# Outer convolution taps on VectorE, an earlier gate fold, and an own order for the last two tiles

## The diff under test

In blocks 0 to 4, TensorE multiplies only the middle three taps; VectorE adds taps 0 and 4 in two operations to a float32 tile `CV`, which ScalarE's SiLU reads. Later blocks keep five taps on TensorE. The first 24 `bdt` steps and the `fold` steps move from block 0 to between the first five tiles' steps, with their loads right after the first tile's. The end is written out as a list of its own: tiles 17 and 16 are scanned in another order against the output projections, and the last tile's statistics, scaling and store go by halves.

```diff
 def order():
+    folds = [[("bdt", 8 * n + cc) for n in range(3)] for cc in range(8)]
-    steps = [("xdma", x) for x in range(5)] + [("gdiag",), ("xstat", 0), ("grow", 0), ("grow", 1), ("xstat", 1)]
+    steps = [("xdma", x) for x in range(5)] + [("gdiag",), ("cd", 0), ("cd", 1), ("xstat", 0), ("grow", 0), ("grow", 1)]
+    steps += [s for f in folds[:5] for s in f] + [("xstat", 1), ("fold", 0), ("fold", 1)]
     for x in range(5):
-        steps += [s for _, e in x_list([x]) for s in e] + {1: [("wld", "mx", 1)], 2: [("wld", "mx", 2), ("wld", "mx", 3)]}.get(x, [])
+        steps += [s for _, e in x_list([x]) for s in e]
+        steps += {0: [("wld", "mx", 1)], 2: [("wld", "mx", 2), ("wld", "mx", 3)]}.get(x, [])
+        if x == 0:
+            steps += [s for f in folds[5:] for s in f]
+        if x < 3:
+            steps += [("fold", 2 * x + 2), ("fold", 2 * x + 3)]
+    steps += [("foldev",)]
     for b in range(5):
         tiles = x_list([x for x in range(4 * b + 5, 4 * b + 9) if x < 32])
-        tiles = [(2.5, [])] + tiles + [(0.5, [])] if b == 0 else tiles + [(1.5, [])]
+        tiles = [(6.0, [])] + tiles + [(0.5, [])] if b == 0 else tiles + [(1.5, [])]
 ...
-            steps += [("ldc", T - 1), ("ldqv", T - 1)]
+        steps += [("ldc", T - 1), ("ldqv", T - 1)]
+        if T == 17:
+            return steps + last_tiles(bulk)
 ...
-    steps += merged(fa_list(16) + [(3.0, [])], fb_list(18) + fb_list(17)) + [s for _, e in fb_list(16) for s in e]
 def fold_lists(b):
     if b == 0:
-        return [(0.3, [("bdt", i)]) for i in range(32)] + [(0.3, [("fold", cc)]) for cc in range(8)] + [(0.3, [("foldev",)])]
+        return [(1.0, [])] + [(0.3, [("bdt", i)]) for i in range(24, 32)]
+def last_tiles(bulk):
 ...
+    placed = [(0.0, [("ldx", 17), ("ldh", 16), ("ldct", 16)])]
+    for T, at in ((17, (0.1, 1.2, 2.8, 4.6, 5.8, 7.2, 8.4)), (16, (9.2, 10.0, 10.3, 11.8, 12.6, 13.0, 14.0))):
+        placed += [(t, e) for t, (_, e) in zip(at, scan_list(1, T))]
+    for T, at in ((18, (0.0, 0.2, 2.6, 2.7, 3.0, 6.3, 8.6)), (17, (9.0, 10.9, 13.4, 13.5, 14.0, 16.0, 18.2)),
+                  (16, (14.6, 16.8, 18.4, 18.5, 19.0, 21.5, 24.5))):
+        placed += [(t, e) for t, (_, e) in zip(at, fa_list(T))]
+    for T, at in ((19, (2.0, 7.0, 10.5, 12.2, 14.0)), (18, (19.5, 23.0, 27.0, 27.2, 29.0)), (17, (26.8, 30.4, 34.2, 34.4, 36.5))):
+        placed += [(t, e) for t, (_, e) in zip(at, fb_list(T))]
 ...
+    return [s for _, e in sorted(placed, key=lambda p: p[0]) for s in e]
 # SyncE
             if x >= 5:
+                sp.wait_ge("c_wmx2", 16)
 ...
-            if x == 4:
+            if x == 0:
                 e.dma_start(out=k.W4[:, :, :], in_=k.w4.rearrange("p (k q) -> p k q", q=4)).then_inc(s["c_w4"], 16)
 ...
 # VectorE
+        elif kind == "conv" and a[0] < 5:
+            b, cc = a
+            n = dve.plan.nth["conv", b, cc]
+            dve.after("pe", "conv", b, cc)
+            if n > 2:
+                dve.wait_ge("act_conv", n - 2)
+            e.scalar_tensor_tensor(out=k.CV[cc % 2][:], in0=k.MXT[b % 2][:, cc, 0:512], scalar=k.CW[:, cc * 5:cc * 5 + 1], in1=mm(dve, k, kind, *a)[:],
+                                   op0=ALU.mult, op1=ALU.add).then_inc(s["dve_conv1"], 1)
+            dve.wait_ge("dve_conv1", n)
+            e.scalar_tensor_tensor(out=k.CV[cc % 2][:], in0=k.MXT[b % 2][:, cc, 4:516], scalar=k.CW[:, cc * 5 + 4:cc * 5 + 5], in1=k.CV[cc % 2][:],
+                                   op0=ALU.mult, op1=ALU.add).then_inc(s["dve_conv"], 1)
 # ScalarE
-            act.after("pe", "conv", b, cc)
+            act.after("dve" if b < 5 else "pe", "conv", b, cc)
 ...
+            summed = k.CV[cc % 2] if b < 5 else mm(act, k, kind, *a)
 # TensorE
-            for j in range(5):
+            taps = range(1, 4) if b < 5 else range(5)
+            for j in taps:
 ...
             cc = a[0]
             pe.wait_ge("c_wg", 16)
-            pe.after("dve", "bdt", 31)
+            pe.after("dve", "bdt", 16 + cc)
```

More of the change, by code:

```diff
@@ L75, in a_list @@
         for cc in range(8):
-            out.append((2.0, [("cd", cc), ("mx", 0, cc), ("mxh", cc)]))
+            out.append((2.0, ([("cd", cc)] if cc >= 2 else []) + [("mx", 0, cc), ("mxh", cc)]))
             if cc >= 1:
@@ L256, in fa_list @@
 def fa_list(T):
-    return [(2.5, [("bn", T)]), (2.0, [("rs", T)]), (0.5, [("nm", T)]), (2.5, [("hn", T)]), (0.5, [("sct", T)]),
+    return [(2.5, [("bn", T)]), (2.0, [("rs", T)]), (0.5, [("nm", T)]), (2.5, [("hn", T)]), (2.8, [("sct", T)]),
             (1.5, [("hT", T), ("ymt", T)]), (5.0, [("ym", T)])]
@@ L263, in fb_list @@
             (1.0, [("outt", T), ("outst", T)])]
+def last_tiles(bulk):
+    pieces = [s for _, e in bulk for s in e]
+    assert sorted(pieces) == sorted([("px", 15, i) for i in range(2)] + [(n, 8, j) for n in ("pz", "band") for j in range(4)]), pieces
+    placed = [(0.0, [("ldx", 17), ("ldh", 16), ("ldct", 16)])]
[6 more added lines that the diff above has]
+        placed += [(t, e) for t, (_, e) in zip(at, fb_list(T))]
+    placed += [(14.1, [("ldx", 16)])]
+    placed += [(t, [("px", 15, i)]) for i, t in enumerate((0.3, 5.0))]
+    placed += [(t, [("pz", 8, j)]) for j, t in enumerate((10.3, 12.0, 14.2, 16.5))]
+    placed += [(t, [("band", 8, j)]) for j, t in enumerate((13.6, 16.0, 18.3, 18.8))]
+    placed += [(34.0, [("wo", 16, 0), ("oo", 16, 0)]), (37.0, [("osqh", 0), ("osh",)]), (37.5, [("wo", 16, 1), ("oo", 16, 1), ("osqh", 1), ("os", 16)])]
+    placed += [(40.0, [("outth", 0), ("outsth", 0), ("outth", 1), ("outsth", 1)])]
+    return [s for _, e in sorted(placed, key=lambda p: p[0]) for s in e]
 def fold_lists(b):
     if b == 0:
-        return [(0.3, [("bdt", i)]) for i in range(32)] + [(0.3, [("fold", cc)]) for cc in range(8)] + [(0.3, [("foldev",)])]
+        return [(1.0, [])] + [(0.3, [("bdt", i)]) for i in range(24, 32)]
     if b == 1:
@@ L293, in order @@
     steps += [("ldx", 30), ("ldx", 29)]
-    for T in range(31, 15, -1):
-        if T >= 17:
-            steps += [("ldc", T - 1), ("ldqv", T - 1)]
+    for T in range(31, 16, -1):
+        steps += [("ldc", T - 1), ("ldqv", T - 1)]
+        if T == 17:
+            return steps + last_tiles(bulk)
         if T == 30:
@@ L313, in order @@
         steps += merged(scan_list(1, T) + ([(6.0, [])] if T <= 17 else []), fa_list(T + 1) if T < 31 else [], fb_list(T + 2) if 16 < T < 30 else [], part)
-    steps += merged(fa_list(16) + [(3.0, [])], fb_list(18) + fb_list(17)) + [s for _, e in fb_list(16) for s in e]
-    return steps
 def mm_drain(st):
@@ L321, in mm_drain @@
     return {"grow": ("act", "grow"), "cT": ("act", "cTa") if kind == "cT" and st[1] % 2 else ("dve", "cTd"), "xT": ("dve", "uTd") if kind == "xT" and st[1] % 2 else ("act", "uTa"), "mx": ("act", "mx"),
-            "conv": ("act", "conv"), "q": ("dve", "q"), "gate": ("dve", "gb1"), "gc": ("act", "gx"), "vt": ("act", "vt"), "S": ("dve", "SR"), "px": ("act", "px"),
+            "conv": ("dve" if kind == "conv" and st[1] < 5 else "act", "conv"), "q": ("dve", "q"), "gate": ("dve", "gb1"), "gc": ("act", "gx"), "vt": ("act", "vt"), "S": ("dve", "SR"), "px": ("act", "px"),
             "pz": ("act", "pz"), "mz": ("act", "mz"), "band": ("dve", "band"), "hT": ("dve", "ymt"), "wo": ("dve", "oo"),
@@ L464, in build_program @@
     k.GF = fresh("gf", [128, 16, 8], F32)
+    k.LS = sb("ls", [128, 128], F32, at[0] - 512)
     k.GD = fresh("gd", [128, 16, 8], F32)
@@ L493, in build_program @@
     k.BMASK = sb("bmask", [128, 32, 4], F32, o_cb + 14336)
-    k.LS = sb("ls", [128, 128], F32, o_cb + 20288)
+    k.CV = [sb(f"cv{i}", [128, 512], F32, o_cb + 16384 + i * 2048) for i in range(2)]
     k.PWF = sb("pwf", [128, 8, 256], F32, o_cb)
@@ L561, in build_program @@
     for i in range(3):
-        nc.sync.wait_ge(sems[f"outst{i}"], 16 * len([T for T in range(16, 32) if T % 3 == i]))
+        nc.sync.wait_ge(sems[f"outst{i}"], 16 * len([T for T in range(16, 32) if T % 3 == i]) + (16 if i == 1 else 0))
     return nc
@@ L586, in sp_program @@
                 e.dma_start(out=k.WG[:, :, :], in_=k.wg.rearrange("p (k q) -> p k q", q=16)).then_inc(s["c_wg"], 16)
+            if x == 7:
                 e.dma_start(out=k.CST[:], in_=k.cst[:, 0:384]).then_inc(s["c_cst"], 16)
@@ L710, in sp_program @@
             e.dma_start(out=k.OO[T % 3][:], in_=k.xl[T * 128:(T + 1) * 128, :]).then_inc(s[f"ldx{T % 3}"], 16)
+        elif kind == "outsth":
+            half = a[0]
+            cols = slice(half * 512, (half + 1) * 512)
+            sp.after("dve", "outth", half)
+            e.dma_start(out=k.out[0:128, cols], in_=k.OO[1][:, cols]).then_inc(s["outst1"], 16)
         elif kind == "outst":
@@ L818, in pool_program @@
                 pool.after("pe", "conv", b - 2, 7)
+                if b - 2 < 5:
+                    pool.after("dve", "conv", b - 2, 7)
                 pool.after("pe", "gate", b - 2)
@@ L853, in pool_program @@
             if a[0] == "mx":
```

(43 more changed lines are left out.)

## The computation

```
u = rms_norm(x, norm_in_g)                       # x: (4, 4096, 1024)
pool_x, pool_z, m_x, m_z = split(u @ w_in)       # four times 1024 columns
y_pool = pool_mixer(pool_x) * silu(pool_z)
c = silu(conv(m_x, conv_w) + conv_b)             # 5 centred taps, each channel for itself
q, k, v = headwise(c, w_q), headwise(c, w_k), headwise(m_x, w_v)   # 4x4 blocks
gates = concat(q, k, v) @ w_gates                # both directions
h = mlstm(q, k, v, gates, forward) + mlstm(..., backward)          # 4 heads of 256, chunks of 128
y_m = (head_norm(h) * mh_norm_w + skip_w * c) * silu(m_z)
out = rms_norm(x + concat(y_pool, y_m) @ w_out, norm_out_g)
```

## Where the time went without the edit

| what | before |
|---|---|
| time, median of 3 runs | 825.48 us (824.87 to 828.02) |
| profiled execution: time, span | 828.28 us, 827.2 us |
| busy, whole span | TensorE 84%, VectorE 49%, ScalarE 47%, GpSimd 36% |
| 25 to 50 us: TensorE, VectorE busy; granted clock | 19.58, 13.42 us; 1.00 |
| 50 to 75 us | 21.33, 7.82 us; 0.71 |
| 75 to 100 us | 22.85, 6.36 us; 0.88 |
| 200 to 225 us | 24.57, 7.34 us; 1.00 |
| 275 to 300 us | 19.27, 16.67 us; 0.92 |
| 780 to 827 us | 27.09, 21.51 us; 0.83 |

### Its profile

The page is one execution under the profiler, slowest core; times in us unless marked ns, Lnnn a source line. Parts: engine busy times, 40 slices in busy tenths (PEclk is TensorE's granted clock), DMA queues, the critical chain, the costliest instruction groups (busy, mean ns, idle before and its releaser), DMA issues.

```text
span 827.2 us, 16295 instructions; the slowest of 8 cores (813.2 to 827.2 us)
## 1 busy us (share of the span) xinstructions
PE 697.2 (84%) x5260; PEld 434.5 (53%) x5260; DVE 404.8 (49%) x841; ACT 386.3 (47%) x680; POOL 300.6 (36%) x353
## 2 busy tenths in 40 slices
PE   3679888898979878798778569999999999999666
PEld 1246444555545545455447346666665666666532
DVE  2461223322244676756735644555454656565444
ACT  4342645577565747557444234434344333444321
POOL 2440433334344325435144043333333333333243
PEclk9996999999999999999989899999999999999979
DMA  8930767386794893677957964777666656666501
GB/s 186 153 92 12 153 155 153 66 146 126 105 202 134 167 225 102 170 164 113 214 143 152 175 139 82 160 135 160 132 150 138 108 146 122 141 128 139 122 27 76
DMA packets 91970, 111.93 MB, mean 135 GB/s; under 512 B 46624, under 2 KB 64928, under 8 KB 90864
## 3 DMA queue, kind: packets, MB, share of 16 engines
q1 hardware_dynamic: 81760, 98.04, 50.3%
q0 software_dynamic: 10128, 12.86, 13.7%
HBM read 78.73 MB, written 34.88 MB: 137 GB/s over the span
## 4 chain that ended last, share of the span: by engine, by line
PE 63%; issue 10%; DVE 8%; DMA 6%; ACT 6%; POOL 4%; SPq 1%; DVEq 1%; ACTq 0%; POOLq 0%
PE ps_mm L1603 13%; PE ps_mm L1394 12%; PE ps_mm L1560 8%; PE ps_mm L1410 7%; PE ps_mm L1548 6%; PE ps_bb L1500 3%; PE ps_pd L1512 2%; ACT sb_hn L1098 2%; DVE sb_cs L1267 2%; DMA SR_s<-sb_sr 2%; DMA sb_xt<-xl 2%; DMA sb_c<-C_s 2%; PE ps_bb L1497 2%; POOL sb_vaf L841 1%; PE ps_mm L1591 1%
## 5 line engine op out<-in xcount | busy, mean ns | idle before, releaser
L1394 PE MATMUL ps_mm<-sb_ut,sb_w_mx 128*128 128x512 bf16 (+1 forms) x512 | 127.9, 400 | 5.5 <-DMA sb_ut<-sb_xn 2.9
L1267 DVE SCALAR_TENSOR_TENSOR sb_cs<-sb_cs,sb_gd,ps_pd 128x514 f32<-128x514 f32 x112 | 83.9, 749 | 26.4 <-PE ps_pd L1512 21.7
L1045 ACT ACTIVATE sb_cb<-sb_cs,sb_gd 128x514 bf16<-128x514 f32 x120 | 85.3, 717 | 15.6 <-DVE sb_cs L1267 14.6
L1410 PE MATMUL ps_mm<-sb_mxt,sb_cd 128*128 128x512 bf16 x320 | 83.5, 396 | 9.1 <-DVE sb_sr L1238 5.8
L1394 PEld LDWEIGHTS ps_mm<-sb_ut,sb_w_mx 128*128 128x128 bf16 x512 | 50.8, 102 | 63.8 <-issue 17.5
L903 POOL TENSOR_TENSOR sb_tt<-sb_tt,sb_c 128x1024 f32<-128x1024 f32 x15 | 31.9, 2125 | 138.4 <-DVE sb_tt L1307 138.4
L991 ACT ACTIVATE sb_mxt<-ps_mm 128x512 bf16<-128x512 f32 (+1 forms) x64 | 37.8, 595 | 88.0 <-PE ps_mm L1394 87.9
L1064 ACT ACTIVATE sb_px<-ps_mm 128x512 bf16<-128x512 f32 x34 | 20.3, 597 | 108.4 <-PE ps_mm L1548 108.4
L1135 DVE SCALAR_TENSOR_TENSOR sb_xn<-sb_xt,sb_ssr,sb_g_in 128x1024 bf16<-128x1024 f32 x32 | 47.8, 1492 | 46.3 <-POOL sb_ssr L798 41.1
L1002 ACT ACTIVATE sb_ctb<-ps_mm,sb_sm 128x512 bf16<-128x512 f32 x64 | 44.1, 692 | 46.4 <-PE ps_mm L1410 46.1
L1548 PE MATMUL ps_mm<-sb_w_px,sb_utp 128*128 128x512 bf16 x240 | 59.2, 392 | 4.5 <-DVE sb_sr L1238 4.5
(11 more groups left out here) (167 smaller groups left out, 1331.2 us busy)
## 6 DMA issues: line engine op xcount, KB each, us to landing
sb_xt<-xl SPq DMA_DIRECT2D x32, 512.0 KB, 5.3
sb_oo<-xl SPq DMA_DIRECT2D x16, 512.0 KB, 10.4
out<-sb_oo SPq DMA_DIRECT2D x16, 512.0 KB, 3.2
HF_s<-sb_hf SPq DMA_DIRECT2D x14, 512.0 KB, 7.9
sb_hf<-HF_s SPq DMA_DIRECT2D x14, 512.0 KB, 9.2
VAR_s<-sb_var SPq DMA_DIRECT2D x16, 257.0 KB, 4.8
UT_s<-sb_ut SPq DMA_DIRECT2D x8, 512.0 KB, 5.8
C_s<-sb_ctb SPq DMA_DIRECT2D x4, 1024.0 KB, 10.5
```

The costliest lines, as they stand in the source:

```text
L1045: e.activation(out=k.CB[T % 2][h][:, :, :], in_=k.CS[h][:, :, :], func=AF.Copy, scale=k.GD[:, T - 16, 4 * d + h:4 * d + h + 1]).then_inc(s ...
L1267: op = e.scalar_tensor_tensor(out=k.CS[h][:, :, :], in0=k.CS[h][:, :, :], scalar=scale, in1=k.PD[:, :, 0:257], op0=ALU.mult, op1=ALU.add)
L1394: op = e.matmul(ps[:, 0:n], lhsT=k.WMX[:, kc, cc * 128:(cc + 1) * 128], rhs=k.UT[b % 2][:, kc, 2:2 + n], start=(kc == 0), stop=(kc == 7))
L1410: op = e.matmul(ps[:], lhsT=k.CD[:, cc * 5 + j, :], rhs=k.MXT[b % 2][:, cc, j:j + 512], start=(j == 0), stop=(j == 4))
```

## Expected

TensorE was taken to bound the kernel where most of the change acts, busy 80 to 90% before 300 us. Convolution 11, fold 4 and tail 6 us off 825.5 gave 804.5, predicted as 805 us, range 790 to 823.

## Measured

Change in run time: +2.4%.

The changed kernel takes 846.32 us (844.33 to 849.51, 4 runs) against 826.75 us before: the ratio is 1.0241 with a 95% interval of 1.0211 to 1.0271. It is slower by about 20 us, outside the predicted range of 790 to 823 us. Some executions of any kernel are slower throughout, with one die at a lower granted clock; ratios and ranges leave them out.

A forecast was written before the change was run, and what follows sets the result against it.

The forecast's parts named there:

- The saving on TensorE: Convolution: two taps fewer in 40 groups, 80 matmuls, save 17 us; a third taken back, 11 us gained.
- That fits: Convolution: VectorE's 80 added operations, 60 us in about 260 us, fit because VectorE is mostly 20 to 50% busy.
- The way to the other side: Five blocks: VectorE's delayed work stalls TensorE some 6 us each, late first projection eats the fold: 834 us; slower 0.11.
- The fold: First block: 24 matmuls, 10 us, move into gaps between first transposes; first projection delayed some us; 4 us net gained.
- The end: After the last statistics: some 10 us idle, half recovered by held-back projections and earlier scans; 6 us with split tile.
- the split last tile: Tail: handling the last tile in split form gains about 0.7 us, within the tail's 6 us.

## Looking back

### Why the prediction was wrong

The kernel was forecast at 805 us and takes 846 us. The main cause is the hand-over of the convolution from TensorE through two dependent VectorE operations to ScalarE: with all of VectorE's added work kept, but ScalarE no longer waiting for its result, the ratio to the kernel before falls from 1.024 to 0.991, 27 us. ScalarE takes its work in order, so while SiLU waits the evictions of projections and values wait behind it, GpSimd and then TensorE wait for those, and the gates wait for the last SiLU. SiLU waits 50 us for VectorE's sum in blocks 1 to 4; with five taps on TensorE it waited some 24 to 31 us for that engine, by kernel and stretch, and 20 us in the kernel where it did not wait for VectorE. How the 27 us divide between the longer way to the gates and the evictions behind SiLU is open. From the kernel before to the changed one, TensorE's granted clock in these blocks falls from 0.95 to 0.84, and its busy time grows by 7 us with fewer matmuls; its idle time grows by 23 us. When ScalarE no longer waits, the clock is back at 0.91, and the same matmuls take 13 us less. So the waits cost at least as much by the clock as by idling.

- *The saving on TensorE* was put at 17 us (80 matmuls of 0.216 us), a third of it taken back. The price of a matmul holds at full clock: three taps take 0.67 us, five took 1.08. But with the two taps simply left out, and nothing added, the kernel gains 0.6%, 5 us, over five taps (0.976 against 0.982, intervals overlapping; no run of either is more than 8.5 us from one of the other): TensorE idles 5 us more and its clock is a little lower, 0.94 in place of 0.97. The 11 us that were counted were too many, by the medians about twice, even before VectorE's part.
- *"That fits"*, the step that failed: VectorE was mostly 20 to 50% busy, so 60 us more were taken as harmless but for a third of the saving. The duration was nearly right (0.74 and 0.96 us for the two operations, where 0.75 was put down for each; 80 of them make 68 us), and the share of busy time said nothing of the order. VectorE's additions with no one waiting for their result cost 1.5%, at most some 13 us; ScalarE's wait costs 27 us on top. The prediction named the lengthened way to SiLU and gave it no time of its own.
- *The way to the other side* (VectorE, in order, delays its other work, with stalls on banks, 834 us) had the right sign and too small a size, and it named the wrong engine for the larger part: ScalarE's wait for the sum, not VectorE's other work, makes 27 us. Its 834 us also don't follow from its terms: 804.5 us with five stalls of 6 us and the fold's 4 us lost are 838.5 us. A price of the held bank is not shown: with VectorE's additions kept and nobody waiting for them, the ratio is 0.991 whether they hold the bank or not, though TensorE does wait 15.8 us for VectorE where they hold it.
- *Missing cover*, a rival that the prediction did not name, would mean that the matmuls taken away had hidden waits that are there in any case. It falls as the main cause: with five taps back on TensorE and VectorE's additions kept, the ratio is 1.038.
- *The fold* was put at 4 us. The first projection comes 6 us later, as foreseen, and block 0 is 10 us shorter: about 4 to 5 us net. With the convolution put back, block 1 still begins at 73 us, against 77 before, so the gain is that of the fold and the loads, which no run separates.
- *The end* was put at 6 us, of which 0.7 us for the split last tile. From the transposes of tile 19 on, before the new order begins, 76 us became 69, and 68 with the convolution put back: about 8 us; the share of the split last tile was not measured. With the convolution put back, fold and end together gain 1.8%, 15 us, against 10 forecast: right in sign, somewhat too small. The sum failed on the convolution alone.

The Trainium skill says in "TensorE: Matmul & The Clock Gate", section "Architectural detail: the array is 16× 32×32, not 1× 128×128", that ScalarE and VectorE work as strict first-in, first-out queues. The trace agrees: in the changed kernel the eviction of values whose matmuls ran at 151.23 us begins at 156.30 us, behind a SiLU that had waited 2.01 us for VectorE.

### What to carry to other kernels

Moving work from a busy engine to one with idle time has to be priced by the chain that it makes: who waits for the result, and what stands behind that waiter in its own order. An engine's share of busy time gives room only for work whose result nobody needs soon. Try what the saving is worth with the work left out altogether; here, with the two taps left out and nothing added, that bound was about 5 us, less than the added operations cost even when nobody waited for them (at most some 13 us). A wait of TensorE can cost twice, once as idle time and once by the lower clock at which the work after it runs: without ScalarE's wait, blocks 1 to 4 of the slowest core had 7 us less idle time and 13 us less busy time for the same matmuls.

### What the runs showed of the hardware

In the changed kernel VectorE's second addition (tap 4 onto the float32 sum), which reads both inputs from SBUF, took 0.75 us in the middle case and up to 2.23 us; the first (tap 0 onto TensorE's sum), which reads one input from PSUM, never took over 0.75 us (instructions of each line in blocks 1 to 4: duration ns min/median/max, first and last start us):

```profile
L1219 DVE SCALAR_TENSOR_TENSOR sb_cv<-sb_mxt,sb_sm,sb_cv x34: 750/752/2232, 73.5 to 269.1; 128x512 f32<-128x512 bf16 x34
```

```profile
L1216 DVE SCALAR_TENSOR_TENSOR sb_cv<-sb_mxt,sb_sm,ps_mm x34: 733/744/749, 72.6 to 268.3; 128x512 f32<-128x512 bf16 x34
```

The long ones lie beside GpSimd's scaling of the values, which takes 1.9 us. In the timeline one starts at 160.40 us, inside a GpSimd operation that runs from 159.68 to 161.57 us, and ends at 162.12 us, 0.55 us after that one:

```profile
160.40 1.72 DVE L1219 SCALAR_TENSOR_TENSOR sb_cv<-sb_mxt,sb_sm,sb_cv 128x512 f32<-128x512 bf16 x1
```

The Trainium skill, "SBUF — State Buffer", section "SBUF: two separate sides", says that a VectorE operation with two inputs in SBUF and a GpSimd operation that reads SBUF exclude each other for a whole instruction. These rows agree. On all eight cores, each of the 56 second additions that began inside a GpSimd scaling ended 0.54 to 0.55 us after it.

They also agree the other way round, and for two bfloat16 inputs. In a kernel that took 0.9915 of the time before, the first addition read two column ranges of the projection in SBUF, and nobody waited for its result. On the slowest core it took 737 to 753 ns in all 40 cases. But GpSimd's scaling took up to 2.41 us in place of 1.89:

```profile
L1214 DVE SCALAR_TENSOR_TENSOR sb_cv<-sb_mxt,sb_sm x40: 737/745/753, 41.1 to 241.8; 128x512 f32<-128x512 bf16 x40
```

```profile
L879 POOL TENSOR_TENSOR sb_vaf<-sb_vaf,sb_w x16: 1886/1892/2409, 93.7 to 233.0; 128x1024 bf16<-128x1024 bf16 x16
```

The long ones are those that began while the first addition ran: 50 on eight cores, 2.34 to 2.41 us each. In the changed kernel, where that addition read one input from PSUM, the 48 scalings that began beside it took 1.88 to 1.90 us. In these cases the operation that began first went at its usual pace, and the other took longer.
